# One group's convolution moved a step later in a hybrid encoder layer, with the first transposes ahead of the shifted copies

### Which function is being tuned?

```python
xn = rms_norm(h, norm1_g)
z = xn @ w_in                                   # u, v of branch A; a, g of branch B
u, v = split(gelu(z_a)); v = layer_norm(v)      # branch A
y_a = u * (W_s v + b)                           # 128-position blocks, 4 heads
hb = a * sigmoid(g)                             # branch B: GLU
hb = causal depthwise conv of 31 taps(hb) + conv_b
y_b = silu(layer_norm(hb))
h = h + concat(y_a, y_b) @ w_out
n = rms_norm(h, norm2_g)
h = h + (silu(n @ w_gate) * (n @ w_up)) @ w_down
y = rms_norm(h, final_norm_g)
```

### What was edited?

The convolution of group g moves from the end of step g into step g+1, behind the v products and the first GLU product of the next group; the last one moves behind the first two FFN steps. E1 follows it, and E2 comes after two more GLU products (before: three). In the first group the DMA transposes are queued ahead of the shifted copies, with two more staging buffers; the load of the spatial weights is queued ahead of the x tiles, and that of the output weights after the shifted copies. ScalarE and VectorE follow in their orders.

```diff
         hsth = place(o_out + 8704, [128, 128], BF16)
...
 
+        def staging(m):
+
+            if m in (2, 3):
+                return hst2[m - 2], s[f"d_hst{m}"], 16
...
+        F3_BANKS = [0, 6, 0, 6]
...
-                sp.dma_start(out=h_d[128 * k:128 * k + 128, lo:lo + 512], in_=hst[m % 2]).then_inc(s[f"d_hst{m % 2}"], 16)
+                buf, done, _ = staging(m)
+                sp.dma_start(out=h_d[128 * k:128 * k + 128, lo:lo + 512], in_=buf).then_inc(done, 16)
 
             def load_hs(g, hf):
-                m = glu_of(g, 2 * hf + 1)
-                sp.wait_ge(s["d_hst0"], 16 * ((m + 2) // 2))
-                sp.wait_ge(s["d_hst1"], 16 * ((m + 1) // 2))
+                for k in (2 * hf, 2 * hf + 1):
+                    _, done, value = staging(glu_of(g, k))
+                    sp.wait_ge(done, value)
...
             sp.wait_ge(s["d_wb0"], 16)
+            sp.dma_start(out=wstf[:], in_=wst_d.rearrange("p (h i) -> p h i", h=4)).then_inc(s["d_wst"], 16)
             sp.wait_ge(s["a_sq1"], 4)
             for k in range(4):
                 load_x(4 + k)
-            sp.dma_start(out=wstf[:], in_=wst_d.rearrange("p (h i) -> p h i", h=4)).then_inc(s["d_wst"], 16)
             sp.dma_start(out=bsb[:], in_=bsb_d.rearrange("p (h i) -> p h i", h=4)).then_inc(s["d_bsb"], 16)
             store_h(0, 0)
             store_h(0, 1)
             sp.wait_ge(s["v_gluh"], 1)
             sp.dma_start(out=h_d[:, 0:HALO].rearrange("(k c) t -> c k t", c=128),
                          in_=hsth.rearrange("p (k t) -> p k t", k=4)).then_inc(s["d_hsth"], 16)
+            transpose_tile(tile_of(4))
+            store_h(0, 2)
+            transpose_tile(tile_of(5))
+            store_h(0, 3)
+            transpose_tile(tile_of(6))
+            transpose_tile(tile_of(7))
             load_hs(0, 0)
-            store_h(0, 2)
-            transpose_tile(tile_of(4))
-            store_h(0, 3)
             load_hs(0, 1)
-            for t in range(5, 8):
-                transpose_tile(tile_of(t))
...
-                    transpose_tile(1 + NT)
                 store_h(g, 0)
                 if g == NG - 1:
+                    transpose_tile(1 + NT)
                     transpose_tile(1 + NT + 1)
...
+                if i == 1:
+                    for hf in range(2):
+                        gp.wait_ge(s[f"d_hs{hf}"], 64)
+                    gp.dma_start(out=wout_f[:], in_=wout_d).then_inc(s["d_wout"], 16)
...
-                    if i == 0:
-                        gp.wait_ge(*dma_T(tile_of(7)))
-                        gp.dma_start(out=wout_f[:], in_=wout_d).then_inc(s["d_wout"], 16)
...
-                b = F_BANKS[j]
+                b = (F3_BANKS if g == NG - 1 else F_BANKS)[j]
...
+                    z_b(i, 0)
+                    for k in range(4):
+                        conv(g, k)
                     for j in range(4):
                         stage_E1(g, j)
-                    for k in range(3):
-                        z_b(i, k)
+                    z_b(i, 1)
+                    z_b(i, 2)
                     for k in range(4):
                         stage_E2(g, k)
                     z_b(i, 3)
                 for h in range(4):
                     spatial(i, h)
                     z_u(i, h)
-                if i == 0:
-                    for j in range(4):
-                        conv(0, j)
-                else:
+                if i >= 1:
                     for j in range(4):
                         stage_F(g, j)
-                    for k in range(4):
-                        conv(i, k)
 
             g = NG - 1
             gate_up(0, 0)
             gate_up(0, 1)
+            for k in range(4):
+                conv(g, k)
+            gate_up(0, 2)
             for j in range(4):
                 stage_E1(g, j)
-            gate_up(0, 2)
             gate_up(0, 3)
+            gate_up(0, 4)
             for k in range(4):
                 stage_E2(g, k)
-            gate_up(0, 4)
             gate_up(1, 0)
             for j in range(4):
                 stage_F(g, j)
...
+                            x_square(4)
                         tanh(glu_of(0, k), ZB_BANKS[k][0])
-                        if k >= 2:
-                            x_square(2 + k)
+                        if k == 2:
+                            x_square(5)
+                            x_square(6)
+                    x_square(7)
                 else:
-                    for k in range(3):
-                        tanh(glu_of(i, k), ZB_BANKS[k][0])
-                        if k < 2:
-                            c_normal(4 * g + 2 * k)
-                            c_normal(4 * g + 2 * k + 1)
+                    tanh(glu_of(i, 0), ZB_BANKS[0][0])
+                    for k in range(4):
...
             silu(0, 0)
             silu(0, 1)
+            for k in range(4):
+                evacuate_conv(g, k)
+            silu(0, 2)
             for j in range(4):
                 c_normal(4 * g + j)
-            silu(0, 2)
             silu(0, 3)
+            silu(0, 4)
             for k in range(4):
                 silu_conv(g, k)
-            silu(0, 4)
             silu(1, 0)
...
+                if m >= 4:
+                    _, done, value = staging(m)
+                    dve.wait_ge(done, value - 16)
+                dve.scalar_tensor_tensor(out=staging(m)[0], in0=sig[m % 2], scalar=1.0, in1=bank(b), op0=ALU.add,
...
-                if i + 1 == NG:
-                    hn_tile(0)
                 if i == 0:
+                    dve.wait_ge(s["d_wst"], 16)
+                    dve.memset(wstf[64:128, :, 0:64], 0.0).then_inc(s["v_wst"], 1)
+                    dve.wait_ge(s["v_wst"], 1)
+                    dve.tensor_copy(out=wsT[:], in_=wstf).then_inc(s["v_wst"], 1)
                     glu(glu_of(0, 1), ZB_BANKS[1][1])
                     dve.wait_ge(s["a_thh"], 1)
                     dve.wait_ge(s["p_zh"], 1)
                     dve.scalar_tensor_tensor(out=hsth, in0=sigh, scalar=1.0, in1=bank(7, 128), op0=ALU.add,
                                              op1=ALU.mult).then_inc(s["v_gluh"], 1)
+                    xs_tile(4)
                     glu(glu_of(0, 2), ZB_BANKS[2][1])
-                    dve.wait_ge(s["d_wst"], 16)
-                    dve.memset(wstf[64:128, :, 0:64], 0.0).then_inc(s["v_wst"], 1)
-                    dve.wait_ge(s["v_wst"], 1)
-                    dve.tensor_copy(out=wsT[:], in_=wstf).then_inc(s["v_wst"], 1)
-                    xs_tile(4)
+                    xs_tile(5)
                     glu(glu_of(0, 3), ZB_BANKS[3][1])
+                    xs_tile(6)
                     dve.wait_ge(s["v_wst"], 2)
                     dve.wait_ge(s["p_rs"], 1)
...
                 else:
+                    if i + 1 == NG:
+                        hn_tile(0)
+                    glu(glu_of(i, 0), ZB_BANKS[0][1])
                     for j in range(4):
                         c_stats(4 * g + j)
                         if j == 2:
-                            glu(glu_of(i, 0), ZB_BANKS[0][1])
-                    glu(glu_of(i, 1), ZB_BANKS[1][1])
+                            glu(glu_of(i, 1), ZB_BANKS[1][1])
...
-                    if i == 0 and h >= 1:
-                        xs_tile(4 + h)
+                    if i == 0 and h == 0:
+                        xs_tile(7)
...
+            multiply(0, 2)
             for j in range(4):
                 c_stats(4 * g + j)
-            multiply(0, 2)
+            multiply(0, 3)
             hn_tile(8)
-            multiply(0, 3)
             multiply(0, 4)
```

More of the change, by code:

```diff
@@ L37 @@
     "d_cpk", "d_g1", "d_xh", "d_x0", "d_x1", "d_x2", "d_x3", "d_wb0", "d_wb1", "d_wv0", "d_wv1", "d_wu", "d_wst", "d_bsb", "d_wout",
-    "d_g2", "d_g3", "d_wa_0", "d_wa_1", "d_wb_0", "d_wb_1", "d_wd_0", "d_wd_1", "d_hsth", "d_hst0", "d_hst1", "d_hs0", "d_hs1",
+    "d_g2", "d_g3", "d_wa_0", "d_wa_1", "d_wb_0", "d_wb_1", "d_wd_0", "d_wd_1", "d_hsth", "d_hst0", "d_hst1", "d_hst2", "d_hst3", "d_hs0", "d_hs1",
     "d_T0", "d_T1", "d_y0", "d_y1", "d_y2", "d_y3",
@@ L153, in build_program @@
         hsth = place(o_out + 8704, [128, 128], BF16)
+        hst2 = cn[2:4]
         hnT = [xsT[0], place(o_v, [128, 8, 512], BF16), xsT[1], place(o_cw, [128, 8, 512], BF16)]
@@ L187, in glu_of @@
             return 4 * g + k
+        def staging(m):
+            if m in (2, 3):
+                return hst2[m - 2], s[f"d_hst{m}"], 16
+            return hst[m % 2], s[f"d_hst{m % 2}"], 16 * ((m - 4) // 2 + 2 if m >= 4 else 1)
         def ffn_chunk(p, g, c):
@@ L721, in c_normal @@
                     act.wait_ge(s["p_E2"], 4 * g)
+                elif j >= 2:
+                    act.wait_ge(s[f"d_hst{j}"], 16)
+                else:
+                    act.wait_ge(s["d_hsth"], 16)
                 act.activation(out=cn[j], in_=bank(E1_BANKS[j]), func=AF.Identity, scale=rc[:, t:t + 1],
@@ L760, in scalar_program @@
```

(39 more changed lines are left out.)

### Where does the old version spend its time?

The page is one execution under the profiler, slowest core; times in us unless marked ns, Lnnn a source line. Parts: engine busy times, 40 slices in busy tenths (PEclk is TensorE's granted clock), DMA queues, the critical chain, the costliest instruction groups (busy, mean ns, idle before and its releaser), DMA issues.

```text
span 741.6 us, 11000 instructions; the slowest of 8 cores (729.9 to 741.6 us)
## 1 busy us (share of the span) xinstructions
PE 693.6 (94%) x3694; PEld 320.0 (43%) x3694; DVE 312.8 (42%) x372; ACT 181.5 (24%) x296; POOL 92.9 (13%) x214
## 2 busy tenths in 40 slices
PE   4877999999998699999999999999999999999994
PEld 1433444544443244444444444444444444444441
DVE  3634544544654144543333333333333343335567
ACT  4323373373353242101111101101110101103233
POOL 3201322421412021010010000100001000001112
PEclk9988999999999799999999999999999999999998
DMA  8987977074069415159062000241006300001224
GB/s 193 177 207 132 202 156 188 8 142 87 22 125 154 77 43 105 40 105 164 1 114 57 1 1 1 47 88 36 1 0 114 57 1 1 1 0 58 114 102 182
DMA packets 50998, 61.26 MB, mean 83 GB/s; under 512 B 31969, under 2 KB 42337, under 8 KB 49794
## 3 DMA queue, kind: packets, MB, share of 16 engines
q1 hardware_dynamic: 46482, 36.97, 20.2%
q0 software_dynamic: 4464, 23.59, 18.9%
HBM read 66.29 MB, written 10.52 MB: 104 GB/s over the span
## 4 chain that ended last, share of the span: by engine, by line
PE 76%; DMA 8%; DVE 4%; issue 3%; POOL 3%; ACT 2%; SPq 1%; POOLq 0%; DVEq 0%; ACTq 0%
PE psall L546 40%; PE psall L559 20%; PE psall L531 6%; DMA arena<-h_scratch 4%; PE psall L495 4%; PE psall L482 2%; DMA h_scratch<-arena 2%; POOL arena L320 2%; PE psall L437 2%; DMA arena<-w_in 1%; PE psall L461 1%; DVE arena L850 1%; PE psall L517 1%; POOL arena L316 1%; ACT arena L696 1%
## 5 line engine op out<-in xcount | busy, mean ns | idle before, releaser
L546 PE MATMUL psall<-arena 128*128 128x512 bf16 x1408 | 318.5, 380 | 0.0
L546 PEld LDWEIGHTS psall<-arena 128*128 128x128 bf16 x1408 | 138.1, 98 | 167.2 <-issue 2.6
L559 PE MATMUL psall<-arena 128*128 128x512 bf16 x704 | 164.8, 379 | 1.2 <-DVE arena L903 1.2
L897 DVE TENSOR_TENSOR arena<-arena,psall 128x512 bf16<-128x512 f32 x88 | 60.5, 688 | 208.1 <-PE psall L546 181.9
L903 DVE TENSOR_TENSOR arena<-arena,psall 128x1024 f32<-128x1024 f32 x80 | 97.6, 1221 | 87.6 <-PE psall L559 87.5
L738 ACT ACTIVATE arena<-psall 128x512 f32<-128x512 f32 x88 | 52.2, 594 | 330.0 <-PE psall L546 330.0
L559 PEld LDWEIGHTS psall<-arena 128*128 128x128 bf16 x704 | 68.7, 98 | 85.0 <-issue 2.6
L665 ACT ACTIVATE arena<-arena 128x1024 bf16<-128x1024 f32 (+1 forms) x49 | 51.7, 1055 | 94.9 <-DVE arena L903 47.1
L316 POOL TENSOR_SCALAR arena<-arena 128x1 f32<-128x1 f32 (+1 forms) x81 | 23.3, 288 | 311.2 <-ACT arena L665 238.7
L437 PE MATMUL psall<-arena 128*128 128x512 bf16 x256 | 57.2, 379 | 2.6 <-ACT arena L696 1.4
L531 PE MATMUL psall<-arena 128*128 128x512 bf16 x256 | 55.9, 379 | 1.3 <-DVE arena L897 1.3
(11 more groups left out here) (57 smaller groups left out, 296.3 us busy)
## 6 DMA issues: line engine op xcount, KB each, us to landing
arena<-h_scratch SPq DMA_DIRECT2D x32, 270.0 KB, 5.8
arena<-x SPq DMA_DIRECT2D x16, 512.0 KB, 8.1
y<-arena SPq DMA_DIRECT2D x16, 512.0 KB, 2.6
arena<-w_gate POOLq DMA_DIRECT2D x8, 512.0 KB, 8.3
arena<-w_up POOLq DMA_DIRECT2D x8, 512.0 KB, 11.6
arena<-w_in POOLq DMA_DIRECT2D x3, 1024.0 KB, 17.9
arena<-w_down POOLq DMA_DIRECT2D x3, 1024.0 KB, 7.7
arena<-w_down POOLq DMA_DIRECT2D x2, 1280.0 KB, 19.1
```

What stands on the lines that cost most here:

```text
L546: ins = pe.matmul(bank(bk), lhsT=wt[:, 1024 * c + 128 * dc:1024 * c + 128 * dc + 128], rhs=hnT[g][:, dc, :], start=(dc == 0), stop=(dc == 7))
L559: ins = pe.matmul(bank(bk + hf), lhsT=actT[ui % 2][:, c, 128 * j:128 * j + 128], rhs=wdb[p % 2][:, 1024 * c + 512 * hf:1024 * c + 512 * hf ...
L897: dve.tensor_tensor(out=actT[ui % 2][:, c, :], in0=sl[m % 2], in1=bank(PU_BANKS[m % 2]), op=ALU.mult).then_inc(s["v_act"], 1)
```

### How long did it take before?

| | us |
|---|---|
| time, median of 3 runs | 740.35 (740.11 to 741.53) |
| the profiled execution: its own time | 743.15 |
| the profiled execution: span of its slowest core | 741.6 |
| TensorE busy | 693.6 (94%) |
| VectorE / ScalarE / GpSimd busy | 312.8 / 181.5 / 92.9 |
| TensorE idle ahead of convolution products, ended by the shifted copies | 13.1, in 2 waits |
| granted TensorE clock, 40 to 82 us / 190 to 238 us / 238 to 276 us | 0.84 / 1.00 / 0.82 |
| DMA share, same stretches | 0.85 / 0.58 / 0.41 |

### Faster or slower?

Run time went down by 1.4%.

The changed kernel took 731.1 us (730.11 us at best) against 740.7 us for the kernel before on the same chip: a ratio of 0.9856, interval 0.9840 to 0.9872, so 1.3 to 1.6% faster. Ratios here leave disturbed executions out; the medians contain them.

What follows compares the result with a forecast made beforehand. The prediction took TensorE to bound the kernel, busy 693.6 of 741.6 us. From 740.35 us it took out 23.8 and added 4 and 6, giving 726.5 us, between 717 and 736 us.

Steps and rivals of the forecast that it cites:

- 23.8 us of TensorE's waits and slow products: Idle and slow time on TensorE at the bias product and the first and last groups' convolutions, all claimed as removed.
- 12.1 us in the first group: Bias product's 5.17 us wait for spatial weights; first convolution's waits of 0.75 and 3.29 us and 2.89 us slow products.
- 11.7 us around the last convolution: Last group's convolution: 9.81 us wait for shifted copies and 1.91 us of slower products after it, both claimed removed.
- 4 us for VectorE's new order ahead of the bias: First group: tile 6's scaling precedes the bias and waits 9.0 us for tile 4's transpose; about 4 us given back.
- 6 us for less cover of the layer norms: Three groups, 2 us each: first transposes wait for the last evacuation; two GLU steps, not three, hide the layer norm.
- The forecast's condition that the FFN's weights arrive in time: First FFN product: weights take 11.7 us after the last u product, with 14.0 us of output products between, just enough.
- The way to a slower kernel: FFN inputs and second group's transposes some 10 us late each, layer norm 4 us a group: about 748 us; slower 0.08.

### Why the prediction came out nearly right

Forecast were 726.5 us (717 to 736), that is 13.9 us less. The sum behind it took out 23.8 us of TensorE's waits and slow products (12.1 us in the first group, 11.7 us around the last convolution) and put in 4 us for VectorE's new order ahead of the bias and 6 us for less cover of the layer norms. Measured were 731.1 us: 9.6 us less by the medians, 10.7 us by the ratio (1.44% of 740.7). The direction and the range held; the sum was 3 to 4 us too large, and its parts played other roles than the prediction gave them. That it still came so close is partly luck, since several errors offset each other.

**The main cause of the gain: the last group's convolution.** With its move alone, everything else as before, the kernel took 0.9834 of the time before; with everything but this move, 1.0004. The wait of 9.81 us for the shifted copies ahead of it falls to 2.12 us, because two FFN steps (7.07 us) now run while the copies arrive, and smaller losses behind it go as a side effect. The prediction had counted the wait and 1.91 us of slow products behind it, 11.7 of 23.8 us; the move is the whole of the net gain.

**The wait for the spatial weights and the first convolution (12.1 us).** They went as forecast: no wait of 5.17 us, no waits of 0.75 and 3.29 us, 128 products in 7.09 us. Two items were not in the sum and nearly cancel: behind the wait of 5.17 us the bias, the first spatial and the first u products had taken 5.5 us and now take 3.3, 2.2 us less, and the output product of the first group now waits 1.38 us for VectorE. Reordering the loads does not pay without the move: with the loads reordered and the convolutions left in place the kernel was 0.95% slower, since its first convolution waited 8.31 us and a u product of the second group another 3.5 us.

**The 4 us put in ahead of the bias.** The size is about right, 1.08 and 2.31 us of waits for VectorE, but not for the reason given. The prediction let the scaling of tile 6 wait for tile 4's transpose to land, 9.0 us. In this stretch the transposes landed in a median of 2.9 us, and that scaling waited 0.58 us:

```profile
44.58 1.28 DVE L844 SCALAR_TENSOR_TENSOR arena<-arena 128x1024 bf16<-128x1024 f32 x1 [4.37 <-POOL arena L330]
49.26 1.28 DVE L844 SCALAR_TENSOR_TENSOR arena<-arena 128x1024 bf16<-128x1024 f32 x1 [0.58 <-DMA arena<-arena]
arena<-arena SPq DMA_TRANSPOSE x4, 2.9
```

The first line is the scaling of tile 4, which waits 4.37 us for GpSimd, the second that of tile 6; the third is the transposes' row among the DMA issues. What TensorE waits for is VectorE working through three scalings of 1.28 us each, the first of them late. That the size came out is luck.

**The middle of the pipeline (6 us allowed).** This term was too small. The convolution output is transposed, normalized and transposed back. The first of these transposes wait 0.95 us for the last evacuation in each of three groups (2.8 us), as the prediction had it. The second wait 5.3 us in all, where the same three groups of before waited 0.27, 0.32 and 1.18 us. And 2.25 us of slow GLU products follow the longest wait (5.86 against 3.61 us; on two other cores looked at it was 1.0 us), which the prediction did not have. Together about 8.6 us more than before, less 1.1 us for a wait of 1.13 us that the last of these steps had before: 7.5 us. Of a lead of 6.1 us at the end of the first output product 1.4 us were left ahead of the last convolution. The reason given, two GLU products too short to hide the layer norm, was wrong: with the layer norm's fourth statistics moved ahead of one GLU operation on VectorE, and the same two products, the waits fell to 0.34 us and the kernel to 0.9767. It was the order on VectorE, where the statistics stood behind a GLU that waited 2.76 us for ScalarE.

**The cover of the last convolution.** The prediction took all 11.7 us as removed. On the profiled core 2.12 us of wait and 1.68 us of slow products (5.32 against 3.64) stayed; on the others between none and 2.5 us of wait stayed, and no slow products. What it left out is that the copies travel together with the FFN's first weights: the changed kernel issued them from 220.1 us, 0.3 us behind those weights, and the last landed 24.0 us after its issue; issued ahead of one transpose, and so 3.6 us ahead of the weights, they landed within 7.6 us, and the wait was gone. The trace of before had shown it for the same four loads (KB each, median us to landing):

```profile
arena<-h_scratch SPq DMA_DIRECT2D x4, 270.0 KB, 22.8
```

**What was not foreseen on the other side.** Behind the last convolution the kernel before also lost 0.87 us at the second transposes, 1.68 us of slow FFN products after that and 1.26 us at the output product; the changed kernel has 0.44 us there. The last two of before:

```profile
271.91 8.75 PE L546 MATMUL psall<-arena 128*128 128x512 bf16 x32
281.92 13.97 PE L531 MATMUL psall<-arena 128*128 128x512 bf16 x64 [1.26 <-DVE arena L897]
```

This 3.4 us made up for what stayed of the copies' wait. On the profiled cores the forecast's 23.8 us, less 3.8 us that stayed at the last convolution, plus these 3.4 us, less 3.4 us of waits for VectorE in the first group, less 7.5 us in the middle, give 12.5 us; with the two items left out above it is 13.3 us. The spans differ by 13.1 us.

**Which execution the rows came from.** The rows were those of the slowest core of an execution of 743.15 us, longer than any timed run of before in the first comparison (740.11 to 741.53). Its last convolution waited 9.81 us; on other cores of the same execution it was 6.7 to 9.2 us. Taking them from the median of 740.35 us was part of the 3 to 4 us too much; how large a part was not isolated. The forecast's condition that the FFN's weights arrive in time held: its first product did not wait for them. The way to a slower kernel that it named, the FFN's inputs and the second group's transposes some 10 us late, did not occur.

### What carries over to other kernels?

When a product waits for a round trip through memory, look for independent work that already stands behind it, and move the product only where such a wait is seen: here one of four moves carried the gain, and the two groups without such a wait lost by it in the order that the change gave VectorE. A gain early in a pipeline has to be followed to the next place where the same work is done: the starts of the same work in the two traces, set side by side, gave leads of 6.1, 4.4, 1.4 and 13.1 us and showed the early gain being spent before any experiment. Where a chain crosses three engines, the order on each of them decides its length, so look for an operation that waits for something else and holds the chain's next link behind it.

### What did the runs show of the hardware?

In the changed kernel a small operation of GpSimd on one column took 0.19 us alone and 1.24 us in the last of the middle steps: it began at 199.40 us while VectorE scaled a tile from two operands in SBUF (199.31 us, 1.28 us long) and ended with it. In the first group the same operation, begun at 45.03 us during such a scaling (44.58 us, 1.28 us long), took 0.89 us and ended with it too. The 1.05 us more of the first case are the difference between the waits of TensorE behind it, 2.46 us in this step and 1.41 us in the first; that it is the cause was not isolated. The Trainium skill, "GPSIMD Engine Reference", section "Specifications", says that GpSimd's interfaces to SBUF are shared with VectorE and contended by its instructions with two SBUF inputs; these times agree.

The last load of shifted copies landed 24.0 us after its issue among weight loads issued by GpSimd, and all four within 7.6 us when issued a few microseconds ahead of them. The Trainium skill, "DMA: Bandwidth & Descriptors", section "Queues, rings and completion order", says that each DMA engine takes turns packet by packet between the queues that have work; the longer landing is what one would expect of that, but no run here isolates it.

The granted clock does not follow the length of one wait. Stretches of the changed kernel (length, busy times of TensorE, its weight loads, VectorE, ScalarE and GpSimd, granted clock, DMA share, GB/s):

```profile
50.00:60.00 10.00, 7.43 (x37) 3.29 (x36) 8.46 (x14) 2.28 (x4) 0.00 (x0) 1.00 0.54 98
200.00:212.00 12.00, 9.54 (x45) 4.43 (x43) 3.67 (x5) 5.93 (x8) 1.46 (x3) 0.72 0.77 134
```

A wait of 2.31 us in the first left the clock at 2.4 GHz; one of 2.46 us amid the small transposes in the second was followed by a stretch at 1.2 GHz (granted 0.50 from 203 to 209 us) and cost 2.25 us more. In the kernel before a wait of only 0.87 us, also amid these transposes, was followed by a mean of 0.86 (269 to 281 us) and cost 1.68 us in the FFN products behind it. With all of the change but the last move, a wait of 0.86 us at the same place cost nothing: granted 1.00, and these products took 7.07 us. What decides it is not shown.
